# Paged-key loads, DVE order and new-key matmuls in a two-layer hybrid decoder step

**Profiler page.** The page is one execution under the profiler, slowest core; times in us unless marked ns, Lnnn a source line. Parts: engine busy times, 40 slices in busy tenths (PEclk is TensorE's granted clock), DMA queues, the critical chain, the costliest instruction groups (busy, mean ns, idle before and its releaser), DMA issues.

```text
span 1584.5 us, 29245 instructions
## 1 busy us (share of the span) xinstructions
PE 1507.1 (95%) x11941; PEld 1425.9 (90%) x11941; DVE 839.6 (53%) x958; ACT 660.6 (42%) x686; POOL 145.0 (9%) x272
## 2 busy tenths in 40 slices
PE   6999999998899999999999999989989989999995
PEld 5999999888677999999999999988877789999995
DVE  5655444445437565554465554544554456655532
ACT  5444336334225454443354433553341444544331
POOL 1000000232223000000000000013322200000000
PEclk9999999999999999999999999999998999999998
DMA  7554543676787555554545545457688635555451
GB/s 256 170 165 156 167 164 126 213 253 206 238 257 220 168 158 160 160 170 158 175 145 170 164 149 170 161 165 255 214 254 268 197 93 187 160 161 169 163 163 37
DMA packets 239946, 284.60 MB, mean 180 GB/s; under 512 B 7985, under 2 KB 222193, under 8 KB 239857
## 3 DMA queue, kind: packets, MB, share of 16 engines
q1 hardware_dynamic: 217840, 211.30, 41.4%
q0 software_dynamic: 21536, 70.67, 14.4%
q10 hardware_dynamic: 480, 1.33, 0.2%
HBM read 275.01 MB, written 8.26 MB: 179 GB/s over the span
## 4 chain that ended last, share of the span: by engine, by line
PE 80%; DMA 5%; issue 4%; ACT 4%; DVE 3%; POOLq 1%; POOL 1%; DVEq 0%; ACTq 0%
PE ps L730 23%; PE ps L732 23%; PE ps L731 23%; DMA kv<-in_cache_k 3%; PE ps L860 2%; PE ps L944 2%; ACT w_hi L474 2%; POOLq L416 1%; PE ps L998 1%; POOL kv L417 1%; PE ps L982 1%; DVE w_lo L1214 1%; DMA kv<-in_cache_v 1%; PE ps L870 1%; PE ps L739 0%
## 5 line engine op out<-in xcount | busy, mean ns | idle before, releaser
L730 PE MATMUL ps<-h_hi,w_hi 128*128 128x288 f32 x2112 | 641.8, 304 | 12.6 <-DVE h_lo L1230 6.2
L731 PE MATMUL ps<-h_hi,w_lo 128*128 128x288 f32 x2112 | 627.2, 297 | 0.0
L732 PE MATMUL ps<-h_lo,w_hi 128*128 128x288 f32 x2112 | 625.4, 296 | 0.0
L1214 DVE TENSOR_TENSOR w_lo<-raw,w_hi 128x2048 fp32r<-128x2048 f32 (+2 forms) x204 | 441.7, 2165 | 285.5 <-ACT w_hi L474 285.3
L474 ACT ACTIVATE w_hi<-raw 128x2048 fp32r<-128x2048 f32 (+2 forms) x204 | 369.8, 1813 | 398.5 <-PE ps L732 396.0
L730 PEld LDWEIGHTS ps<-h_hi,w_hi 128*128 128x128 f32 x2112 | 400.4, 190 | 36.2 <-issue 30.5
L731 PEld LDWEIGHTS ps<-h_hi,w_lo 128*128 128x128 f32 x2112 | 400.8, 190 | 0.6
L732 PEld LDWEIGHTS ps<-h_lo,w_hi 128*128 128x128 f32 x2112 | 401.2, 190 | 0.0
L730 PE MATMUL ps<-arena,w_hi 128*128 128x288 f32 x704 | 208.3, 296 | 0.0
L731 PE MATMUL ps<-arena,w_lo 128*128 128x288 f32 x704 | 208.0, 295 | 0.0
L732 PE MATMUL ps<-arena,w_hi 128*128 128x288 f32 x704 | 207.5, 295 | 0.0
(11 more groups left out here) (202 smaller groups left out, 1355.3 us busy)
## 6 DMA issues: line engine op xcount, KB each, us to landing
raw<-in_w_ffn SPq DMA_DIRECT2D x104, 1024.0 KB, 5.3
raw<-in_w_in SPq DMA_DIRECT2D x44, 1024.0 KB, 6.4
kv<-in_cache_k POOLq DMA_DIRECT2D x128, 256.0 KB, 3.8
kv<-in_cache_v POOLq DMA_DIRECT2D x128, 256.0 KB, 3.8
raw<-in_w_ffn SPq DMA_DIRECT2D x32, 896.0 KB, 4.7
raw<-in_w_o SPq DMA_DIRECT2D x8, 1024.0 KB, 5.7
attn_s<-in_state_ret SPq DMA_DIRECT2D x8, 512.0 KB, 8.1
out<-attn_s SPq DMA_DIRECT2D x8, 512.0 KB, 4.3
```

The costliest lines, as they stand in the source:

```text
L730: pe.matmul(out, w, x, start=start, stop=False)
L731: pe.matmul(out, wl, x, start=False, stop=False)
L732: return pe.matmul(out, w, xl, start=False, stop=stop)
L1214: dve.tensor_tensor(w_lo[:, at, 0:n], raw[:, at, 0:n], w_hi[:, k % 2, 0:n].bitcast(F32), ALU.subtract)\
```

**Starting point.**

- median of three executions: 1597.15 us
- the profiled execution: 1586.09 us, span 1584.5 us, mean granted clock 0.986
- PE matmul: busy 1507.1 us (95%)
- PE weight load: busy 1425.9 us (90%), beside PE's matmuls
- DVE, ACT, POOL: busy 839.6 us (53%), 660.6 us (42%), 145.0 us (9%)
- key stage: 276 to 392 us in the first layer, 1047 to 1161 us in the second

**Reference program.**

```
x += 0.5 * SwiGLU_1(rms(x))
h  = rms(x);  z = h @ W_in          # 1024 -> 5632: attention q|k|v, retention q|k|v|gate, two merge gates
oA = block-sparse causal softmax attention (8 heads x 64, q and k RMS-normed per head, ALiBi)
oR = retention (4 heads x 128), group norm, times silu(gate)
x += W_o(sigmoid(gA) * (oA @ P_A) + sigmoid(gR) * (oR @ P_R))
x += 0.5 * SwiGLU_2(rms(x))         # 1024 -> 2816 -> 1024
```

**Patch.** Five edits:

1. POOL no longer loops; each unit is written out. It reads the four page numbers of a unit into registers before it waits, and then waits and issues for two pages at a time: the first pair waits for the first half of the slot's former unit, the second for the other half. The pages of each half of a slot count up a semaphore of their own; PE waits for a half ahead of the transposes or products that use it.
2. In odd K units DVE does `lo_slab` after `k_transposed(u, 1)`.
3. DVE does `z_half(3, 0)` ahead of `qk_norm(0)` and the copies into `q_blocks`.
4. At the end of prompt attention DVE does `values_out(1)` and `prompt_transposed(1)` first, then `z_half(20, 0)` and `lo_slab(ZIN + 21)`.
5. `q_blocks` is laid out by chunk first, then sequence, so that four sequences stand side by side; the scores of the new keys are 8 matmuls with 128 stationary columns in place of 32 with 32.

```diff
-        q_blocks = sb("q_blocks", [P, DEC_BATCH, 4, 32])
+        q_blocks = sb("q_blocks", [P, 4, DEC_BATCH, 32])
...
-        kv_loaded = [signal(f"kv_loaded{s}", 16, 0, 64) for s in range(2)]
+        kv_loaded = [[signal(f"kv_loaded{s}{half}", 16, 0, 32) for half in range(2)] for s in range(2)]
...
-                def load_unit(cache, g, n, slot, unit):
-
-                    pool.wait_ge(kv_used.sem, kv_used.after(layer, 2 * unit - 2))
-                    for j in range(4):
-                        page = pool.value_load(pages[0:1, ds(n + (4 * g + j) * N_PAGES, 1)], min_val=0, max_val=N_POOL - 1)
-                        pool.dma_start(kv[:, slot, j:j + 1, :], cache[ds(layer * N_POOL + page, 1), :, :].rearrange("a p n -> p a n"))\
-                            .then_inc(kv_loaded[slot].sem, 16)
+                def load_unit(cache, unit):
+
+                    g, n, slot = unit // N_PAGES % 2, unit % N_PAGES, unit % 2
+                    of_layer = cache[layer * N_POOL:(layer + 1) * N_POOL, :, :]
+                    page = [pool.value_load(pages[0:1, n + (4 * g + j) * N_PAGES:n + (4 * g + j) * N_PAGES + 1], min_val=0, max_val=N_POOL - 1)
+                            for j in range(4)]
+                    for half in range(2):
+                        pool.wait_ge(kv_used.sem, kv_used.after(layer, 2 * unit - 3 + half))
+                        for j in (2 * half, 2 * half + 1):
+                            pool.dma_start(kv[:, slot, j:j + 1, :], of_layer[ds(page[j], 1), :, :].rearrange("a p n -> p a n"))\
+                                .then_inc(kv_loaded[slot][half].sem, 16)
...
-                def load_units(cache, g, first):
-                    with pool.Fori(0, N_PAGES // 2) as i:
-                        for s in range(2):
-                            load_unit(cache, g, i * 2 + s, s, i * 2 + (first + s))
-
-                load_units(k_pages, 0, 0)
+                def load_units(cache, first):
+                    for unit in range(first, first + N_PAGES):
+                        load_unit(cache, unit)
+
+                load_units(k_pages, 0)
...
                 def transposes(u, half):
 
+                    pe.wait_ge(kv_loaded[u % 2][half].sem, kv_loaded[u % 2][half].after(layer, u // 2 + 1))
                     pe.wait_ge(kt_act.sem, kt_act.after(layer, 2 * u + half))
...
-                            last = pe.matmul(ps[32 * j:32 * j + 32, 6, 0:P], q_blocks[:, 4 * (u // 8) + j, c, :],
+                            last = pe.matmul(ps[32 * j:32 * j + 32, 6, 0:P], q_blocks[:, c, 4 * (u // 8) + j, :],
...
-                                for j in range(4):
-                                    last = pe.matmul(ps[32 * j:32 * j + 32, 7, g * TS:(g + 1) * TS], q_blocks[:, 4 * g + j, c, :],
-                                                     z[:, ZK + c, SEQ:T], start=c == 0, stop=c == 3)
+                                last = pe.matmul(ps[:, 7, g * TS:(g + 1) * TS], q_blocks[:, c, 4 * g:4 * g + 4, :].rearrange("p b n -> p (b n)"),
+                                                 z[:, ZK + c, SEQ:T], start=c == 0, stop=c == 3)
...
-                    pe.wait_ge(kv_loaded[n % 2].sem, kv_loaded[n % 2].after(layer, 8 + v // 2 + 1))
                     for j in range(4):
+                        if j % 2 == 0:
+                            pe.wait_ge(kv_loaded[n % 2][j // 2].sem, kv_loaded[n % 2][j // 2].after(layer, 8 + v // 2 + 1))
...
                 lo_slab(ZIN + 4)
+                z_half(3, 0)
                 qk_norm(0, G_Q)
...
                 last.then_inc(q_blocks_done.sem, 1)
-                z_half(3, 0)
                 z_half(3, 1)
...
                     z_half(4 + (u + 1) // 2, (u + 1) % 2)
-                    if u % 2:
-                        lo_slab(ZIN + 6 + u // 2)
                     if u == 12:
                         key_rows()
                     k_transposed(u, 1)
+                    if u % 2:
+                        lo_slab(ZIN + 6 + u // 2)
...
                 prompt_norm(1)
-                lo_slab(ZIN + 21)
-                z_half(20, 0)
                 values_out(1)
                 prompt_transposed(1)
+                z_half(20, 0)
+                lo_slab(ZIN + 21)
                 ret_lo()
```

More of the change, by code:

```diff
@@ L440, in _ @@
                                v_tok[0:TS, 2, :]).then_inc(kv_stored.sem, 16)
-                load_units(k_pages, 1, 8)
-                load_units(v_pages, 0, 16)
-                load_units(v_pages, 1, 24)
+                load_units(k_pages, 8)
+                load_units(v_pages, 16)
+                load_units(v_pages, 24)
             pool.wait_ge(kv_stored.sem, kv_stored.after(DEPTH - 1, 4))
@@ L888, in _ @@
                     m, t = 5 + u // 2, u % 2
-                    pe.wait_ge(kv_loaded[u % 2].sem, kv_loaded[u % 2].after(layer, u // 2 + 1))
                     transposes(u, 0)
@@ L1345, in _ @@
                         rows, col = slice(64 * half, 64 * half + 64), 8 * c + 4 * half
-                        last = dve.tensor_copy(q_blocks[rows, :, c, col:col + 4],
+                        last = dve.tensor_copy(q_blocks[rows, c, :, col:col + 4],
                                                z[rows, ZQ + c, SEQ:T].rearrange("p (b q) -> p b q", b=8))
                 last.then_inc(q_blocks_done.sem, 1)
-                z_half(3, 0)
                 z_half(3, 1)
```

**Outcome.** New time over old: 0.974, so faster.

Five executions of the changed kernel have a median of 1549.29 us, against 1597.15 us before; the measured ratio is 0.974, interval 0.970 to 0.978. Six more executions in a later set, beside eleven of the kernel before, gave 1562.89 against 1593.72 us, ratio 0.979 (0.975 to 0.983). The forecast, 1564.5 us, is a ratio of 0.980, inside the second interval and just outside the first. So the sign was right and the size was near, and two sets of one kernel differ by 13.6 us.

A forecast was written before the change was run, and what follows sets the result against it. PE was taken as the bound, busy nearly all the time. Terms of 9.4 + 8.1 + 5.0 + 4.0 + 4.3 + 3.4 - 1.6 = 32.6 us gave 1553.5 us profiled, 1564.5 us against the median; range 1551 to 1587 us.

The forecast's parts named there:

- clock at the end: Stretch 515 to 520 us, both layers: clock loss after edit 4's idle time regained, 3.4 us, bounds 0 and 3.4.
- The waits named in the earlier trace rows: Five PE waits touched by the change, 35.0 us of idle in two layers, all on the path that sets the end.
- rival B: Page loads: fuller DMA engines make landings later, PE waits for pages, only 10.1 us stay, 1587 us; chance 0.12.
- the 11.1 us of room that a half had: Key pages: time from a half's release until PE wants it, against 8.2 to 10.3 us needed to load it.
- Rivals C and D: C: page edits and copy order do not work, 1589 us, chance 0.05; D: POOL bounds the key stage, 1615 us, 0.06.
- the cap by ACT's roots: Edit 3, start of the key stage: gain limited by ACT's chain to 2.75 + 1.25 = 4.0 us, bounds 2.5 to 4.4.
- the new wait at unit 0: Transposes of unit 0: PE would wait up to 1.5 us a layer for DVE's copy, in place of L1325.
- rival A: Retention stage and end: clock falls in both layers, 3.4 us not regained, 5 us lost, 1573 us; chance 0.15.
- the median's 11 us above the profiled execution: Kernel before: median 1597.15 us against 1586.09 us profiled; the difference of 11.1 us was carried unchanged to the forecast.

The follow-up runs named there:

- the kernel with three more edits: The changed kernel with narrow new-key products, the key norm behind DVE's first key copy, and the last probability transposes one quarter later: 1548.89 us, ratio to before 0.9717.

**Why the prediction was right, by its own steps.**

Each term of the sum is set against the experiment that undoes its edit. The forecast column is the prediction's; 29.2 us is its sum without the 3.4 us for the clock.

| step | forecast | measured, clock-free |
|---|---|---|
| edit 1, key and value pages | 9.4 + 5.0 | 16.4 |
| edit 2 | 8.1 | 8.7 |
| edit 3 | 4.0, of it 1.7 by the fall at 266 us | 2.6, and 1.7 for that fall |
| edit 4 | 4.3 | 4.9 |
| edit 5 | -1.6 | -1.4 |
| sum | 29.2 with that fall | 31.2 without it; the change as a whole 28 to 30 |
| clock at the end | 3.4 | two falls of 3.4 us gone, 3.4, and as much or more lost elsewhere |

**Right.** The waits named in the earlier trace rows were on the path, each went with its edit, and the parts add up to the whole within 1 to 3 us. Edit 1 was low by 2 us: I had kept 2 us of key waits for the stores between units 7 and 8 and for fuller DMA engines, and 0.6 us remained. The engines did get fuller, stretch of the key stage, as in the earlier trace rows:

```profile
270.00:380.00 110.00, 108.01 (x1242) 101.64 (x1241) 61.79 (x112) 45.29 (x61) 37.00 (x68) 1.00 0.74 241
```

A share of 0.74 at 241 GB/s for 0.68 at 210: rival B's premise held, its consequence did not, and I put that down to the 11.1 us of room that a half had. Value pages took 4.3 us to land in the median for 3.8 before, and PE waits 0.6 us for them. Rivals C and D fell with it. In edit 3 the cap by ACT's roots was right, and the new wait at unit 0 is 1.0 us a layer for the 1.5 that I allowed.

**Edit 4** worked as computed: timeline of DVE, ACT and PE, against the earlier trace rows.

```profile
504.09 1.23 DVE L1493 COPY work<-ps 128x1024 f32<-128x1024 f32 x1 [1.02 <-PE ps L1038]
...
504.09 0.60 ACT L639 ACTIVATE work<-ps 128x512 f32<-128x512 f32 x1 [0.86 <-PE ps L1038]
...
505.56 0.43 PE L1048 MATMUL ps<-work,v_tok 128*64 128x128 f32 x2
```

**Mis-sized.** The price of edit 5 was right against the 1.04 us of the earlier trace rows, but the narrow group takes 0.71 us where nothing interrupts it, so it loses about 1.1 us a layer by the timeline (2.2 us) and 1.4 us by the clock-free span.

**The clock term did not come out as a net gain.** The three falls behind idle waits went (at 266, 515 and 1287 us), 5.1 us in all. But in the retention stage the profiled executions stood at 0.50 for 20 us before, 34 us after, and 48 us in the second set; each us of that loses half a us. The prediction named this itself: it would be wrong as a whole "if the clock falls in more stretches than before", and in the profiles it does: outside the last 25 us, five stretches at 0.50 before (two of them in that stage) and seven after; the second set has five, longer ones. This is the mechanism of rival A, but it took only the clock's part. Between the two profiled executions the gain is 27.25 us for the 32.6 of the sum; beside the second set's own kernel before it is 30.8 us, at medians of the mean clock of 0.981 before and 0.982 after. So 27.5 us of forecast waits and work came out at 28 to 30, and 5.1 us of forecast clock at 0 to 1: that the two errors partly cancel is luck. Whether the falls in the retention stage grow with this change, or only differed in these executions, is open.

I also carried the median's 11 us above the profiled execution unchanged, as if it were a constant. It is mostly clock: the six executions of the kernel with three more edits run from 0.973 to 0.994, and each 0.01 is some 14 us. That, more than any term of the sum, puts one set 15 us and the other 2 us under the forecast. Why the same kernel had 0.992 in one set and 0.982 in the other is open.

**What to carry to other kernels.**

Where a loader waits for a buffer that its user frees in pieces, wait, load and signal by the piece; that was worth more than faster issue, and both are cheap. In an engine's queue put the short operation that PE waits for ahead of the long one that it wants later, and check the room of the long one in the last pass too. Fewer instructions are no gain where the many run side by side. Compare small edits by span times granted clock, at mean clocks near each other, and then by time.

**What was not expected of the hardware.**

The clock fell with PE's queue not idle, and no fall was left but the one at the end of the span once 56 of 64 products with 128 loaded and 4 moved columns were gone (mean clock 0.996 and 0.997, for 0.973 to 0.994 in the executions compared here of kernels that compute all). The Trainium skill (TensorE: Matmul & The Clock Gate, HAM oscillation) ties such falls to waits for data between groups of matmuls; the falls at 266, 500 and 1261 us stand right behind waits of 2.1 to 2.2 us, most of those of the retention stage behind none. 64 instructions on four column groups started 0.011 us apart.
